# A chunked delta rule computed in 35 steps between the expert picks of the tile ahead of it

### Which function is being tuned?

```python
def reference(x, ...):
    hn = rms_norm(h, norm_mix_gain[layer])
    proj = jnp.einsum('bsd,dc->bsc', hn, w_in[layer])
    p_in, q_raw, k_raw, v_raw, z, b_raw, a_raw = jnp.split(proj, SPLIT_POINTS, axis=-1)
    pool_out = multiscale_pool_mixer(p_in, ...)
    gdn_out = gated_deltanet_mixer(q_raw, k_raw, v_raw, z, b_raw, a_raw, ...)
    h = h + jnp.einsum('bsc,cd->bsd', jnp.concatenate([pool_out, gdn_out], axis=-1), w_out[layer])
    hf = rms_norm(h, norm_ffn_gain[layer])
    h = h + peer_ffn(hf, ...)
    return rms_norm(h, norm_final_gain)

def gated_delta_rule_chunked(q, k, v, g, beta):        # per chunk of 64 tokens
    a_mat = jnp.where(strict, kk * decay, 0.0) + jnp.eye(CHUNK)
    sol = triangular_solve(a_mat, concat([v_beta, k_beta * exp(gcum)]))   # u, w
    def step(state, inp):
        v_new = u_n - w_n @ state
        o_n = qd_n @ state + qk_n @ v_new
        state = state * cd_n + kd_n.T @ v_new
```

### Which lines change?

The loop of block 4 and the whole of block 5 are gone. The delta rule of a tile is done in the expert block, for two pairs of heads (`u` = 2 t and 2 t + 1; 256 columns per instruction), each in 35 steps. Step s of a pair is a function `delta(s, u)` on each of DVE, ACT and PE. Of tile t + 1, pair 0 has its steps behind the picks 7 to 41 of tile t, pair 1 behind 39 to 73. For tile 0 both pairs go step by step together ahead of the first pick, with the 32 quarters of query-weight products put between from step 8.

- q, k, v, z and the pooling output are stored to DRAM in block 2 (the four `kept_tiles`, `z_tiles`, `pool_tiles` stores); SP waits for their landing at the end of that block. SP loads them again for each pair (1 KB a partition) and tile.
- The masks of the levels are made on DVE by comparing a matrix of level numbers, no longer on GpSimd.
- `Silu` of z moves to block 2 (ACT, behind the second projection).
- ACT gets an `Exp` at step 2 and a `Sqrt` at step 31 of each pair.
- The diagonals have 4 buffers, not 8.
- The output projection of tile t + 1 has four parts behind picks 69, 71, 74 and 76; residual, norm and transposes behind 78 to 85 (transposes at 83, before at 95).
- GpSimd starts gathering when all query weights and the mixed tile 0 are made.

```diff
+                sp.wait_ge(z_silu, 1)
+                for b in range(2):
+                    sp.dma_start(z_tiles[:, b, :, :].rearrange("t p k -> p t k"), ...).then_inc(z_stored, 16)
...
+                for u in range(12):
...
+                    sp.dma_start(kept_tiles[u // 4, :, b, :, h * P:(h + 1) * P].rearrange("t p k -> p t k"), ...).then_inc(qkv_stored, 16)
+                sp.wait_ge(qkv_stored, 16 * 12)
...
+        STEPS = 35
+        FIRST_SLOT = (7, 39)
+        WEIGHTS = 8
+        PROJECT = (69, 71, 74, 76)
+        RESIDUAL, NEXT_SUM, NEXT_MEAN, NEXT_ROOT, QUERY, TURN, TURNED = 78, 79, 80, 81, 82, 83, 85
...
+        def deltas(q, n):
+            return [(q - first, 2 * n + b) for b, first in enumerate(FIRST_SLOT) if 0 <= q - first < STEPS]
...
+                def load_others(u):
+                    sp.wait_ge(D["o_made"], u)
+                    sp.dma_start(place(u).q_dec, kept_tiles[0, u // 2, u % 2, :, :]).then_inc(D["qv_in"], 16)
+                    sp.dma_start(place(u).keys, kept_tiles[2, u // 2, u % 2, :, :]).then_inc(D["qv_in"], 16)
...
             @block.scalar
+                    if s == 2:
+                        act.wait_ge(D["diff_made"], u + 1)
+                        A.activation(at.dec, at.dec, ACT.Exp)
+                        A.activation(at.row, at.half[0], ACT.Exp).then_inc(D["exps_made"], 1)
...
+                    elif s in range(6, 6 + 3 * NL, 3):
+                        act.wait_ge(D["prod_made"], nth(u, s // 3 - 2, NL))
+                        A.activation(at.dec, at.half[1], ACT.Copy).then_inc(D["prod_kept"], 1)
...
+                    elif s == 31:
+                        act.wait_ge(D["mean_made"], u + 1)
+                        A.activation(at.roots, at.means, ACT.Sqrt).then_inc(D["root_made"], 1)
...
             @block.vector
+                    elif s in range(8, 8 + 3 * NL, 3):
+                        n = s // 3 - 2
+                        dve.wait_ge(D["corr_made"], nth(u, n, NL))
+                        if n < NL - 1:
+                            V.tensor_tensor(at.row, at.row, at.half[2], ALU.subtract).then_inc(D["inv_done"], 1)
+                        V.tensor_tensor(at.inv_t, at.inv_t, at.half[3], ALU.subtract).then_inc(D["level_done"], 1)
+                        if n < NL - 1:
+                            lower(n + 1, u)
...
+                for t in range(TILES):
+                    last = t == TILES - 1
+                    for q in range(PICKS):
...
+                        V.tensor_tensor_reduce(out=row, in0=row, in1=hf_tile[t % 2], ..., accum_out=dots[:, k:k + 1]).then_inc(X["dot_made"], 1)
+                        if n + AHEAD < TILES * PHEADS:
+                            search(k, n + AHEAD, (j + AHEAD) % PHEADS)
...
+                            for s, u in deltas(q, t + 1):
+                                delta(s, u)
...
             @block.tensor
+                    if s == 0:
+                        pe.wait_ge(D["rhs_made"], u + 1)
+                        PE.matmul(at.half[0], ones, at.dec, start=True, stop=True)
+                        PE.matmul(at.half[1], ones, at.row, start=True, stop=True).then_inc(D["rows_made"], 1)
...
+                    elif s in range(5, 5 + 3 * NL, 3):
+                        pe.wait_ge(D["lower_made"], nth(u, n, NL))
...
+                        two(at.half[1], at.dec, at.row).then_inc(D["prod_made"], 1)
+                    elif s in range(6, 6 + 3 * NL, 3):
+                        pe.wait_ge(D["prod_kept"], nth(u, n, NL))
...
+                        if n < NL - 1:
+                            two(at.half[2], at.inv_t, at.dec)
+                        two(at.half[3], at.dec, at.inv_t).then_inc(D["corr_made"], 1)
...
+                for s in range(STEPS):
+                    delta(s, 0)
+                    delta(s, 1)
+                    if s >= WEIGHTS:
+                        weight_product(s - WEIGHTS)
+                for n in range(STEPS - WEIGHTS, HALVES):
+                    weight_product(n)
+                pe.wait_ge(w_out_in, 16)
+                for part in range(4):
+                    project(0, part)
+                turn(0)
```

More of the change, by code:

```diff
@@ L39 @@
 LOW = -3.0e38
+WORK = 9952
+DIAGS = 4
 class Chain:
@@ L550, in build @@
[L550 to L556, removed]
@@ L1242, in _ @@
                     for k in range(TOPK):
[L1243 removed]
+                        search(k, n, n)
                 gate(0, 0)
[L1245 to L1248 removed]
+                for t in range(TILES):
+                    last = t == TILES - 1
+                    for q in range(PICKS):
+                        j, k = q // TOPK, q % TOPK
+                        n = t * PHEADS + j
+                        dve.wait_ge(got[k % RING], (n * TOPK + k) // RING * 16 + 16)
+                        row = ring[k % RING][:, 0:DM]
+                        V.tensor_tensor_reduce(out=row, in0=row, in1=hf_tile[t % 2], scale=1.0, scalar=0.0, op0=ALU.mult, op1=ALU.add,
+                                               accum_out=dots[:, k:k + 1]).then_inc(X["dot_made"], 1)
+                        if n + AHEAD < TILES * PHEADS:
+                            search(k, n + AHEAD, (j + AHEAD) % PHEADS)
+                        if t > 0:
+                            if q == 3:
+                                take_sum(t - 1)
+                            if q == 7:
+                                final_mean(t - 1)
+                            if q == 11:
+                                final_out(t - 1)
+                        if not last:
+                            for s, u in deltas(q, t + 1):
+                                delta(s, u)
+                            if q == RESIDUAL:
+                                residual(t + 1)
+                            if q == NEXT_MEAN:
+                                next_mean(t + 1)
+                            if q == QUERY:
+                                query(t + 1)
+                        if k == 11 and n + 1 < TILES * PHEADS:
+                            gate(n + 1, (j + 1) % PHEADS)
                 take_sum(TILES - 1)
@@ L1331, in _ @@
-                tile(0, first=True)
-                for t in range(1, TILES - 2):
-                    tile(t)
-                tile(TILES - 2, after=1)
-                tile(TILES - 1, after=0)
+                pe.wait_ge(w_score_kept, HALVES)
+                for n in range(AHEAD + 1):
+                    head(n, n)
+                for t in range(TILES):
+                    last = t == TILES - 1
+                    if t > 1:
+                        pe.wait_ge(X["summed"], t - 1)
+                    for q in range(PICKS):
+                        j, k = q // TOPK, q % TOPK
+                        pe.wait_ge(X["diag_made"], t * PICKS + q + 1)
+                        for half in range(2):
+                            m = PE.matmul(sums[t % 2][half], diag[k % DIAGS], ring[k % RING][:, DM + half * HALF:DM + (half + 1) * HALF],
+                                          start=(q == 0), stop=(q == PICKS - 1))
+                        m.then_inc(X["used"], 1)
+                        n = t * PHEADS + j + 1 + AHEAD
+                        if not last:
+                            for s, u in deltas(q, t + 1):
+                                delta(s, u)
+                            for part in range(4):
+                                if q == PROJECT[part]:
+                                    project(t + 1, part)
+                            if q == TURN:
+                                turn(t + 1)
+                        if k == SCORES and n < TILES * PHEADS:
+                            if j + 1 + AHEAD == PHEADS:
+                                pe.wait_ge(X["hf_kept"], t + 2)
+                            head(n, n % PHEADS)
```

839 lines of the change are left out of this document (367 added, 472 removed).

### Where does the old version spend its time?

The page is one execution under the profiler, slowest core; times in us unless marked ns, Lnnn a source line. Parts: engine busy times, 40 slices in busy tenths (PEclk is TensorE's granted clock), DMA queues, the critical chain, the costliest instruction groups (busy, mean ns, idle before and its releaser), DMA issues.

```text
span 3404.2 us, 29357 instructions
## 1 busy us (share of the span) xinstructions
PE 2891.4 (85%) x8340; PEld 1424.5 (42%) x8340; DVE 2136.0 (63%) x4933; ACT 1351.8 (40%) x3773; POOL 1250.7 (37%) x1224
## 2 busy tenths in 40 slices
PE   8999677778889888988898889889988988888887
PEld 5444566654444333433343334334433433333332
DVE  1276444436666667666666776666666666667664
ACT  2043222223444444444444444444444444444443
POOL 1000222104444444444454444444444444444343
PEclk9999799989999999999999999999999999999999
DMA  3011000039999999999999999999999999999997
GB/s 127 28 37 62 1 1 0 0 117 378 414 414 422 421 421 421 405 422 421 417 412 421 422 403 422 422 421 401 421 421 421 402 421 422 421 417 421 420 421 331
DMA packets 164945, 1122.69 MB, mean 330 GB/s; under 512 B 18112, under 2 KB 23744, under 8 KB 33472
## 3 DMA queue, kind: packets, MB, share of 16 engines
q0 software_dynamic: 147456, 1073.81, 76.2%
q1 hardware_dynamic: 17344, 47.23, 3.7%
HBM read 1112.58 MB, written 8.39 MB: 329 GB/s over the span
## 4 chain that ended last, share of the span: by engine, by line
DMA 37%; PE 29%; ACT 6%; DVE 4%; issue 1%; POOL 0%; ACTq 0%; POOLq 0%; DVEq 0%
DMA ring_mem<-in_experts,work 37%; PE bank L1298 22%; PE bank L1279 5%; DVE ring_mem L1211 3%; PE bank L1269 2%; ACT work L1068 2%; ACT work L1064 1%; ACT L1062 1%; ACT L1033 1%; ACT work L1062 1%; POOL ring_mem L974 0%; PE bank L813 0%; PE bank L1259 0%; ACT L1042 0%; ACT work L1033 0%
## 5 line engine op out<-in xcount | busy, mean ns | idle before, releaser
L1298 PE MATMUL bank<-ring_mem,work 128*128 128x512 f32 x4096 | 1941.0, 616 | 330.4 <-ACT work L1068 325.8
L1211 DVE CUSTOM_DVE_ANT_0 ring_mem<-ring_mem,work 128x1024 f32<-128x1024 f32 x1024 | 1254.9, 1225 | 751.7 <-DMA ring_mem<-in_experts,work 749.5
L974 POOL DMA_INDIRECT ring_mem<-in_experts,work x1024 | 1111.8, 1086 | 1440.3 <-PE bank L1298 1361.1
L1298 PEld LDWEIGHTS bank<-ring_mem,work 128*128 128x128 f32 x4096 | 751.6, 193 | 1472.3 <-ACT work L1068 751.3
L1062 ACT ACTIVATE work<-work 128x1 f32<-128x1 f32 x1024 | 207.4, 203 | 1354.0 <-DVE work L1211 1348.8
L1068 ACT ACTIVATE work<-kept,work 128x128 f32<-128x128 f32 x1024 | 411.2, 402 | 33.5
L1064 ACT ACTIVATE work<-work 128x1 f32<-128x1 f32 x1024 | 301.5, 294 | 33.2
L1279 PE MATMUL bank<-late,work 128*128 128x256 f32 x1024 | 247.0, 397 | 31.3 <-ACT late L820 19.1
L1279 PEld LDWEIGHTS bank<-late,work 128*128 128x128 f32 x1024 | 203.3, 200 | 89.1 <-issue 27.1
L355 PE MATMUL bank<-ring_mem,late 128*128 128x512 f32 x512 | 221.9, 592 | 1.1 <-PEq L189 1.1
L721 PE MATMUL bank<-ring_mem 128*128 128x128 f32 x960 | 137.5, 304 | 34.6 <-DVE ring_mem L661 10.6
(11 more groups left out here) (193 smaller groups left out, 1946.3 us busy)
## 6 DMA issues: line engine op xcount, KB each, us to landing
ring_mem<-in_experts,work POOLq DMA_INDIRECT x1024
late<-in_wc SPq DMA_DIRECT2D x16, 512.0 KB, 3.3
work<-in_w_query SPq DMA_DIRECT2D x10, 512.0 KB
x_all<-in_w_out SPq DMA_DIRECT2D x1, 4096.0 KB, 12.6
work<-in_x SPq DMA_DIRECT2D x8, 512.0 KB
out<-work SPq DMA_DIRECT2D x8, 512.0 KB
work<-mixed_tiles SPq DMA_DIRECT2D x7, 512.0 KB
work<-in_w_query SPq DMA_DIRECT2D x6, 576.0 KB, 4.9
```

The source lines that it names most:

```text
L974: G.indirect_dma_start(ring[k % RING], None, a["experts"], bass.IndirectOffsetOnAxis(ap=pick_now[:, k:k + 1], axis=0)).then_inc(got[k % RI ...
L1211: V.tensor_tensor_reduce(out=row, in0=row, in1=hf_tile[t % 2], scale=1.0, scalar=0.0, op0=ALU.mult, op1=ALU.add, accum_out=dots[:, k:k + 1 ...
L1298: m = PE.matmul(sums[t % 2][half], diag[k % RING], ring[k % RING][:, DM + half * HALF:DM + (half + 1) * HALF], start=(at(j, START) and k = ...
```

### How long did it take before?

| | us |
|---|---|
| three runs | 3406.42, 3407.98, 3410.16 (median 3407.98) |
| the profiled execution | 3405.97 |
| its span, first to last instruction | 3404.2 |
| mean granted TensorE clock | 0.967 of full speed |

### Did it help?

The kernel now needs 7.7% less time.

The kernel after takes **3146.39 us** in the median of four runs (3143.83 to 3147.22); the kernel before, run beside it, 3407.2 (3404.49 to 3410.16). The ratio is 0.9233, 95% interval 0.9217 to 0.9249. The forecast was 3161, 14.6 us more. The profiled execution took 3143.83, 1.8 us over its span of 3142.0.

What follows compares the result with a forecast made beforehand. Serial part of 767.5 us, then a DMA-bound loop with PE slack. First gather at 474, plus 2627 without losses, plus 56 lost, gave a 3157 span; with 1.8 and 2.0 above it, 3161 us, range 3080 to 3255.

Steps and rivals of the forecast that it cites:

- (a) Store wait: Before the decay block SP waits for the last of twelve stores to land: 5 us, bounds 2 and 9.
- (b) Tile 0 of the delta rule: Steps of both pairs with query weights woven in, ahead of the gathers: 80 us, bounds 59 and 107.
- (c), (d): Projection of tile 0, 14 us, then residual to first gather, unchanged at 25.5 us; first gather at 474.
- Traffic: Reloading q, k, v, z and pooling adds 0.8 MB of DMA traffic to each tile: 1.9 us.
- Steps in the loop: PE 16 us late per tile from steps, projection and transposes, 8 free: 8 us lost, 56 in seven tiles.
- The old dip: The DMA dip behind the old kernel's transposes, about 1.7 us a tile, goes as they move to pick 83.
- The periods: Times between `take_sum` in the gather loop: some 332 us each, the last near 323.
- Tile 0 of the gathers: Without losses 348 us: old 358.3, less 12.6 of query-weight loads, plus 1.9 of new loads.
- No loss: Rival for the loop: the gather queue absorbs all lateness or stalls overlap; 3105 us, 3080 to 3135; chance 0.24.
- Crowded picks bound: Rival for the step picks: stalls twice as large, 27 us a tile lost; 3294 us, 3215 to 3380; chance 0.19.
- Landing late: Rival: a pair's q and v loads queue behind gathers beyond 15.2 us, so both pairs wait; 3231 us; chance 0.05.
- One pick at a time: Rival: DVE waits each of 68 picks for PE's same pick, 145 us a tile; about 4064 us; chance 0.04.

Runs made afterwards that it cites:

- weights_last: Kernel after with all 32 quarters of tile 0's query weights behind the 35 steps, z loads ahead of the query loads: 3144.92 us.
- x_four_times: Kernel after with the residual tile of x loaded four times over from tile 2 on, 9.4 MB more: 3165.51 us.
- pe_early: Kernel after with 24 us of idle PE products added in each of tiles 0 to 6, four behind each of picks 12 to 38: 3283.15 us.
- pe_late: Kernel after with 24 us of idle PE products added in each of tiles 0 to 6, four behind each of picks 92 to 118: 3166.74 us.
- spread_only: Kernel after with projection parts behind picks 69, 73, 77 and 81, residual to transposes at 83 to 90, steps unmoved: 3129.34 us.
- copy_for_sqrt: Kernel after with the `Sqrt` of step 31 replaced by a `Copy`, which needs no table load: 3131.4 us.
- gap_only: Kernel after with the first pair's steps starting at pick 5 in place of 7, the second pair staying at 39: 3130.53 us.
- early_spread: Kernel after with pairs starting at picks 1 and 33, projection behind 64, 69, 75 and 81, residual to transposes at 83 to 90: 3115.73 us.
- mid_spread: Kernel after with pairs starting at picks 4 and 36, projection behind 67, 72, 77 and 81, residual to transposes at 83 to 90: 3120.99 us.

### Why was the prediction right, and what it had right by luck?

The sum was 14.6 us too high: 2.9 at the first gather (474 against 471.1), 9.2 in tile 0 (356 against 346.8), 3.4 in the seven periods (2319 against 2315.6), and 1.1 the other way at the end and in what lies around the span; 0.2 are rounding.

- **What bounds the kernel**: right. The DMA engines bound the loop still, and 296 us of delta rule left the serial part.
- **(a) Store wait**: 5, measured 3.7, inside the bounds of 2 and 9.
- **(b) Tile 0 of the delta rule**: 80 forecast, 79.1 measured, from two wrong parts. I counted 69 us for the steps of two pairs; weights_last shows 48.5. I counted a third to a half of 28 us of weights as uncovered; it is 30.6 of 32.7. The step that failed is the cover: the steps leave PE only 11.8 us idle, and not even that was filled. That 80 came out is luck. Its bounds do not follow from their own terms either: nothing covered is 69 + 28 = 97 and not 107, and the low end of 59 leaves out the 4.5 us that stand behind everything.
- **(c), (d)**: 14 and 25.5, measured 13.9 and 24.6 from the end of the projection.
- **Traffic**: 1.9 us a tile; x_four_times bears out its kind, 19 of 22 us.
- **Steps in the loop**: 8 us a tile of loss, measured 8.9 (333.3 less 324.4). The mechanism is right, and its main terms are of the right size: PE 8 us late from the steps (7.8), 8 more from projection and what follows (10.3, with the peak already behind the scores), 8 free (9.0), 8 lost (9.1 in the third tile). Three of its terms have experiments of their own: the place of the work (pe_early, pe_late), the projection (spread_only), the `Sqrt` at 1 us each (copy_for_sqrt). The other stalls inside a pair, 8.5 us by my count, were not taken one by one. One stall I had put at nothing: the second pair's step 1 behind ACT's last step of the first, 2.9 us a tile, and gap_only gained 16 us without it. So the 8 us from the steps is a right sum of terms that are in part not the right ones.
- **The old dip** was mis-sized: 1.7 us, read from a share of 0.06 in one window. The period before lost 325.7 - 322.5 = 3.2. With that the change's own cost in the loop is 5.7 us a tile and the traffic, which is the 7.6 measured. The error cancels against my base of 324.3, where 325.7 was due: luck again.
- **The periods**: "some 332, the last near 323", measured 333.3 and 315.7. The old last one was 316.0 as well; my 324.3 was a mean over seven that hid the shorter last one.
- **Tile 0 of the gathers**: its dip is there as in the others, 0.91 in the window 691 to 711. What was too high is the 348 taken as its base. SP issues the x, the pooling and the first pair's q, k and v of tile 1 before the first gather, so behind it come only eight loads of 128 KB, as much as the two mixed tiles before: the 1.9 us that I added are not there. And the old 358.3 had losses of its own that I left in: its first two stretches of 20 us ran at 358 and 340 GB/s, which is 6.8 us of transfer less than at 421; in the kernel after they ran at 363 and 421, 2.8 us less. Some smaller old dips (398 and 403 GB/s, 907 to 1008 us) went too.
- **Rivals.** *No loss* falls with the dips and the table. *Crowded picks bound* (27 us a tile) is the state of pe_early, 28 a tile, not of this kernel: it wanted PE late by 35 us. *Landing late* falls: 7.3 us, half of the 15.2 allowed, and nobody waits. *One pick at a time* wanted 145 us more in a tile, where 7.6 came.
- **Left open**: the 5 us a tile that no arrangement gave back. At the start of early_spread's tile DVE is the fullest engine, but mid_spread has no dip there and lost as much, so that start alone does not set the floor. What does wasn't found, nor was it tried whether more ring slots would lower it.

### What carries over to other kernels?

When an engine with slack on the average gets new work beside a stream that bounds the kernel, count its lateness pick by pick and not its share: while the peak is high, what is lost is the peak less what the queue gives back (here 9 of 18 us). Then the place of the work is worth as much as its size: moving the same 35 steps of each pair six picks ahead gave 28 us. No arrangement gave more than 31: with the dip in one place gone, some 5 us a tile were lost in others. And a right sum can come from wrong parts: take the parts apart once, as weights_last does, before carrying either of them on.

### What was not expected of the hardware?

- The queue gives back 8.3 to 9.2 us of lateness, but only of a large one; of a peak of 10 it gave back some 5. Nor is late work free in the picks with slack: 24 us of products there cost 2.9 us a tile (20 us in seven).
- Loads of 128 KB, issued among gathers that keep 421 GB/s moving, land in 7.3 us, while a gather takes 13.4 us to land in the median of the page. So they don't wait for all the gathers issued ahead of them.
- 256 records of the weights' product took 32.7 us, 0.128 us each, not the 0.11 of a single group of 16 with its filling taken off. Of that, 0.6 us are two waits for loads, and the first 96 ran at a mean granted clock of 0.89 (0.134 each); the next 96, at 1.00, took 0.121.
